# Forty unread products behind the last scattering of a two-layer trunk

## The edit

A new function `tail_products` issues matmuls on PE, and it is called once, behind `overflow`, as PE's last act. None of them waits, none sets a semaphore, and nobody reads what they leave in banks 0 and 1. `four` issues four products; the two loops issue three times two each.

```
+        def tail_products():
+
+            def four(out_, stationary, moving):
+                for t in range(4):
+                    nc.tensor.matmul(out_, stationary(t), moving(t), start=True, stop=True)
+
+            def wide(t):
+                return w_hi[:, t, 0:512]
+
+            def whole(t):
+                return hT_hi[0][:, t, :]
+
+            def halves(t):
+                return w_hi[:, 0:2, 256 * (t % 2):256 * (t % 2) + 256]
+
+            four(pb[0], whole, wide)
+            four(pb[1][0:PLACES], lambda t: hT_hi[0][:, t, 0:PLACES], wide)
+            four(pb[0], lambda t: hT_hi[0][:, 0, :], wide)
+            four(pb[1], whole, halves)
+            four(pb[0][:, 0:256], whole, lambda t: w_hi[:, t, 0:256])
+            for t in range(3):
+                nc.tensor.matmul(pb[1], w_hi[:, t, 0:P], halves(t), start=True, stop=True)
+                nc.tensor.matmul(pb[0][:, 0:256], w_lo[:, t, 0:P], w_hi[:, 0, 0:256], start=True, stop=True)
+            for t in range(3):
+                nc.tensor.matmul(pb[1], w_hi[:, t, 0:P], wide(t), start=True, stop=True)
+                nc.tensor.matmul(pb[0][:, 0:256], w_lo[:, t, 0:P], w_hi[:, 0, 0:256], start=True, stop=True)
+            four(pb[0], lambda t: w_hi[:, t, 512:512 + P], wide)
+            every = hT_hi[0].rearrange("p j t -> p (j t)")
+            four(pb[1], lambda t: every[:, t:t + 509:4], wide)
...
             route_pe(pe)
             overflow(pe, moe_pe, moe_pe(pe, 0))
+            tail_products()
```

## What the kernel has to compute

```
def _moe(h, router, w_gate, w_up, w_down):
    ...
    out = jnp.zeros((T, D), h.dtype).at[buf_tok].add((yg * buf_gate[:, None]).astype(h.dtype))
    return out.reshape(B, S, D)

def reference(...):
    ...
            h = h + _moe(_rmsnorm(h, moe_norm[i]), moe_router[i], moe_w_gate[i], moe_w_up[i], moe_w_down[i])
    return _rmsnorm(h, final_norm)
```

## The kernel as it stood

| | us |
|---|---|
| median of the runs | 1524.66 |
| lowest and highest run | 1524.54, 1525.82 |
| span of the profiled execution, first to last instruction | 1522.2 |
| PE busy | 1501.6 |
| DVE busy | 1260.4 |
| ACT busy | 1096.9 |

### Its profile

How to read it: one execution, slowest core, us unless ns; L and a number is a source line. 1 busy time by engine, 2 the same in 40 slices (tenths; PEclk the granted TensorE clock), 3 DMA queues, 4 the chain that set the end, 5 groups by cost and what they waited for, 6 DMA issues and landing times.

```text
span 1522.2 us, 22198 instructions
## 1 busy us (share of the span) xinstructions
PE 1501.6 (99%) x7296; PEld 1237.4 (81%) x7296; DVE 1260.4 (83%) x1554; ACT 1096.9 (72%) x1383; POOL 25.2 (2%) x21
## 2 busy tenths in 40 slices
PE   9999999999999989999999999999999999999997
PEld 7778888888877778888888888888888888888885
DVE  5577676666667669999999999999999999999997
ACT  6565555555567748788788888888788788788886
POOL 0000000000000000000000000000000000000000
PEclk9999999999999999999999999999999999999999
DMA  9534374565555479999999999999999999999970
GB/s 337 192 111 137 122 267 166 195 209 184 186 165 187 159 266 352 395 369 389 383 381 378 384 378 377 378 388 372 381 392 364 381 392 361 390 388 357 412 273 30
DMA packets 193225, 454.00 MB, mean 298 GB/s; under 512 B 8177, under 2 KB 12145, under 8 KB 192913
## 3 DMA queue, kind: packets, MB, share of 16 engines
q1 hardware_dynamic: 190560, 443.72, 78.4%
q0 software_dynamic: 2608, 9.57, 2.4%
HBM read 447.37 MB, written 5.90 MB: 298 GB/s over the span
## 4 chain that ended last, share of the span: by engine, by line
PE 94%; DVE 3%; ACT 2%; issue 1%; ACTq 0%; DVEq 0%
PE bank L297 26%; PE bank L299 25%; PE bank L298 25%; PE bank L1476 6%; PE bank L1478 3%; PE bank L2005 1%; DVE w_lo L310 1%; PE bank L367 1%; PE bank L795 1%; ACT w_hi L306 0%; PE bank L1451 0%; PE bank L1297 0%; PE bank L784 0%; PE bank L1772 0%; PE bank L1288 0%
## 5 line engine op out<-in xcount | busy, mean ns | idle before, releaser
L310 DVE TENSOR_TENSOR w_lo<-ring_low,w_hi 128x1024 fp32r<-128x1024 f32 (+2 forms) x442 | 532.2, 1216 | 88.6 <-ACT w_hi L306 60.6
L306 ACT ACTIVATE w_hi<-ring_low 128x1024 fp32r<-128x1024 f32 (+2 forms) x442 | 465.8, 1055 | 133.7 <-PE bank L299 126.6
L310 DVE TENSOR_TENSOR w_lo<-ring,w_hi 128x1024 fp32r<-128x1024 f32 x336 | 404.2, 1222 | 39.1 <-ACT w_hi L306 15.7
L306 ACT ACTIVATE w_hi<-ring 128x1024 fp32r<-128x1024 f32 x336 | 354.2, 1061 | 81.4 <-PE bank L299 81.4
L297 PE MATMUL bank<-w_hi,xe_hi 128*128 128x512 f32 x896 | 353.7, 395 | 0.8 <-DVE xe_lo L1757 0.6
L299 PE MATMUL bank<-w_hi,xe_lo 128*128 128x512 f32 x896 | 349.2, 390 | 0.0
L298 PE MATMUL bank<-w_lo,xe_hi 128*128 128x512 f32 x896 | 348.7, 389 | 0.0
L299 PEld LDWEIGHTS bank<-w_hi,xe_lo 128*128 128x128 f32 x896 | 168.2, 188 | 35.9
L297 PEld LDWEIGHTS bank<-w_hi,xe_hi 128*128 128x128 f32 x896 | 168.3, 188 | 34.6 <-DVE xe_lo L1757 0.8
L298 PEld LDWEIGHTS bank<-w_lo,xe_hi 128*128 128x128 f32 x896 | 168.4, 188 | 33.3
L297 PE MATMUL bank<-w_hi,hT_hi 128*128 128x512 f32 x448 | 175.8, 392 | 0.0
(11 more groups left out here) (310 smaller groups left out, 1648.0 us busy)
## 6 DMA issues: line engine op xcount, KB each, us to landing
ring<-m_gate_dram SPq DMA_DIRECT2D x72, 1024.0 KB, 6.0
ring_low<-m_down_dram SPq DMA_DIRECT2D x72, 1024.0 KB, 6.5
ring<-m_up_dram SPq DMA_DIRECT2D x56, 1024.0 KB, 6.3
ring_low<-m_up_dram SPq DMA_DIRECT2D x56, 1024.0 KB, 6.7
ring_low<-m_gate_dram SPq DMA_DIRECT2D x40, 1024.0 KB, 6.0
ring<-m_down_dram SPq DMA_DIRECT2D x40, 1024.0 KB, 6.3
ring_low<-f_gate_dram SPq DMA_DIRECT2D x14, 1024.0 KB, 5.4
ring_low<-f_up_dram SPq DMA_DIRECT2D x14, 1024.0 KB, 6.1
```

What stands on the lines that cost most here:

```text
L306: nc.scalar.activation(w_hi[:, buf, 0:width], src, ACT.Copy).then_inc(hi_ready, 1)
L310: nc.vector.tensor_tensor(w_lo[:, buf, 0:width], src, f32(w_hi[:, buf, 0:width]), ALU.subtract).then_inc(split_ready, 1)
```

## A guess before measuring

PE bounds the whole run, but norm, transfer and closing barrier set the end. First product 1515.9, products 8.14, overhang 0.16: PE empty at 1524.2, span 1524.5, 2.3 us later; 1524.66 + 2.3 = 1527.0 us, range 1525.6 to 1529.6.

## On the chip

Change in run time: +0.21%.

The changed kernel takes 1528.1 us (median of 11 runs, 1526.06 to 1529.34), against 1524.84 us for the kernel before in the same measurement. One of the 11 executions before took 5805 us; it moves that median by 0.03 us. The ratio to the kernel before is 1.0021, with a 95% interval from 1.0013 to 1.0029. In two further measurements the same kernel came out at 1528.4 us, ratio 1.0026 [1.0016, 1.0037], and at 1528.51 us, ratio 1.0025 [1.0015, 1.0034]. So it is slower by 3.3 to 3.9 us. The forecast was 1527.0 us with the range 1525.6 to 1529.6: the range holds it, and the likeliest case is 1.1 us too low. The loss in the medians is a little over the 3.05 us of "no change", but each of the three intervals also holds smaller losses, so the side of that bound isn't settled.

What follows compares the result with a forecast made beforehand.

Steps and rivals of the forecast that it cites:

- The bound: End of the program: norm, transfer and closing barrier set it before, with PE idle for 9 us; afterwards PE's drain does.
- The start of the products: Behind the last scattering: PE's branch over the unrun If body takes 3.9 us from 1511.9, first product at 1515.9.
- The products: The 40 matmuls behind the branch: 4.54 + 0.96 + 0.48 + 2.16 = 8.14 us.
- the overhang: Last product of the 40: ends 0.39 us behind its start and not 0.227, adding 0.16 us.
- The strided weight loads: Last group of four products: loads with a stride of four elements cost 0 to 0.5 us extra, taken as 0.
- The clock: Granted clock at the products: whole in the likeliest case; a fall to half after PE's idle gap got chance 0.30.
- The price of a stretch of 3.4 us: Products under 3.4 us of half clock: half of that is lost, 1.7 us.
- The argument against a fall: Around PE's gap: full 512-column products stand ahead and behind, unlike the sparse 8-column products before an earlier fall.
- the first rival: Products behind the branch: the clock falls to half for one stretch, +4.0 us, 1528.7 us; chance of a fall 0.30.
- the first part: PE's end without a clock fall: span ends at 1524.5 in place of 1522.2, 2.3 us later.
- A second page of code: Among the products: they stop for another instruction packet, at most 3 us, 1.5 in the middle, 1528.5 us; chance 0.06.
- Hidden, or left out by the build: Branch paid beside the scattering, or unread products dropped by the build: no change, 1524.7 us; chance 0.10.

Runs made afterwards that it cites:

- arm: Changed kernel with all 40 products in the arm of an If that PE falls into, further passes in its Else: 1525.03 us, ratio 1.0003 to the kernel before.
- filled: Changed kernel with 12 more 512-column products between the last scattering and the branch, the 40 still behind it: 1526.33 us, ratio 1.0013 to the kernel before.
- half: Changed kernel with only the first five groups of four, 20 products: 1524.59 us, ratio 1.0000 to the kernel before.
- late: Changed kernel with one more wait ahead of the products, for the norm's first scaled block: 1529.43 us, ratio 1.0034 to the kernel before.
- ahead: Changed kernel with all 40 products issued between the last scattering and the branch of the If: 1525.12 us, ratio 1.0005 to the kernel before.
- again2: The changed kernel itself, measured a third time, on the chip of the variant with the filled gap: 1528.51 us, ratio 1.0025 to the kernel before.

## Looking back

### Why the prediction was nearly right

**The bound.** Right. Before, the exit of SP set the end; now PE's does, and SP waits 2.3 us for it. Half of the products cost nothing that shows (ratio 1.0000).

**The start of the products.** Right. The branch took 3.6 us in place of 3.9, but began at 1512.3 in place of 1511.9, so it ended at 1515.9 where 1515.8 was foretold, and the first product came at 1515.99, forecast 1515.9. That it came out to a tenth is partly luck: the two differences nearly cancel. In the nine profiles the jump takes 3.3 to 4.6 us, and `arm` shows that it is the jump.

**The products.** Right. Forecast 8.30 us with the overhang; measured 8.40 us behind the branch (in `filled` 8.39) and 8.30 us in `arm`. The strided weight loads, bounded at 0 to 0.5 us, do take longer, and cost nothing:

```profile
L2109 PEld LDWEIGHTS bank<-w_hi,hT_hi 128*128 128x128 f32 x4 | 1.0, 310 | 0.0
L2109 PEld LDWEIGHTS bank<-w_hi 128*128 128x128 f32 x1 | 0.2, 187 | 0.0
```

A strided load is 310 ns, an ordinary one 187; the matmuls behind both groups of four span 1.10 and 1.09 us.

**The clock.** This is the step that was off. I gave the fall a chance of 0.30 and made the whole clock the likeliest case. The price of a stretch of 3.4 us was right: 1.7 us forecast, 1.6 measured. The weight was wrong: of the 30 runs of the changed kernel in three measurements, 27 have a span of 1525.6 us or more, and none of the 11 with the gap filled has one above 1525.1.

The mean clock of each run bears this out. In the nine profiles the only half-clock stretches are the one around the routing (6.8 or 10.2 us) and the one at the end, and half of their summed length, over the span, is what the mean lacks: 10.2 us give 0.997, the 10.2 + 3.4 of `half` 0.996, the 10.2 + 6.8 of `late` 0.994. All 22 runs of `filled` and `arm`, which have no gap, are at 0.997 or 0.998. Of the 30 runs of the changed kernel 8 are at 0.997 (spans 1524.2 to 1526.3), 11 at 0.996 (1525.6 to 1527.2) and 11 at 0.994 (1526.6 to 1527.8). So 22 of them had more time at half clock than the routing took in any profile. The 11 at 0.994 need some 17 us of it, and with at most 10.2 at the routing that leaves some 7 us for the end. This is an inference from means with three decimals: one run of `ahead`, without the gap, is at 0.996 too (its span, 1525.3, is the longest of its 11), and no profile shows a fall of over 3.4 us in the changed kernel. The 5 runs at 0.997 that are not short, 1526.0 to 1526.3, fit the fall of `again2`, whose profiled run is one of them.

The argument against a fall had been that dense products stand ahead of the gap and behind it. They don't protect from it: in `again2` the clock fell 0.7 us after dense products had started again. So the first rival (1528.7 us) describes the typical run, and the forecast the lucky one.

**The sum over both.** The filled kernel puts the part without the clock at 1526.33 - 1524.60 = 1.7 us and the clock's part at 1528.51 - 1526.33 = 2.2 us. The clock's part is more than the 1.6 us of one fall of 3.4 us; the runs at 0.994, 6 of the 11 of `again2`, would fit that. My 2.3 us for the first part was 0.6 high for a plain reason: it was made against one execution with a span of 1522.2, and I took the 2.5 us between that and the median of 1524.66 for time around the span. In every measurement a run's time is 1.8 to 1.9 us above its own span; the other 0.6 us were that this execution was a short one (the 27 runs of the kernel before beside `filled` have a median span of 1522.7). The foretold span of 1524.5 with 1.9 us gives 1526.4, and the filled kernel takes 1526.33. The two errors have opposite signs: 2.2 too little and 0.6 too much make the 1.6 us by which the forecast loss of 2.3 us falls short in this measurement; in the first it is 1.0 us. The first rival's 4.0 us came close to the measured 3.9 by the same luck: its first part was 0.6 too high and its clock part 0.5 too low.

**The other rivals.** A second page of code: no hole among the products in any profile, though its packet arrives with them running (at 1516.7 in the changed kernel). Hidden, or left out by the build: refuted by 40 more matmuls and by PE's drain.

**What stays open.** Whether the 0.3 to 0.5 us of `ahead` and `arm` are real. Both intervals hold 1. In `ahead` the branch's code is fetched while the output is under way, and the transfers took 4.1 us to land in place of 3.6, but that is one profile. What makes the clock fall in one run and not in the next isn't shown either: the length of the gap alone doesn't sort the profiles (2.19 and 2.72 us with a fall, 2.46 and 2.60 us without). No kernel here beats the one before; none of these edits touches the path through norm and transfer that set its end.

### What to carry to other kernels

Idle time on an engine at the end of a program need not be usable from its first microsecond: look in the queue's own instructions for a branch, and if it jumps, count from the end of the jump (here 3.6 us). Work that has to go there belongs ahead of the jump or in the arm that falls through, where the jump runs beside it (1525.1 and 1525.0 us against 1528.4 and 1528.5). And a gap of two to three microseconds on TensorE is to be priced, as seen here, with a half-clock stretch behind it: twelve useless products in the gap made a kernel 2.2 us faster.

### What the runs showed of the hardware

- A taken jump over a long body cost PE's sequencer 3.3 to 4.6 us in all nine profiles; the same kind of branch not taken 0.08 us.
- PE's sequencer ran ahead of the array by the same amount each time: in the changed kernel its drain is issued at 1520.6, when 23 of 40 products have started; in `again2`, with the clock at half, at 1522.3, with 23 started as well. So 17 products, some 34 instructions with their loads, stood issued ahead. So the jump of `ahead` and `arm` was issued at 1517.5, with products still to run until 1521.3, and was nearly or wholly covered.
- After a fall the clock was back 3.4 us later under steady products (`again2`, `half`), and 6.8 us later where the fall came in the idle gap (`late`, products from 2.2 us after the fall).
- Weight loads with a stride of four elements took 310 ns in place of 187, hidden behind 512-column matmuls; loads of 96 columns took 161 ns, and the products behind them started as far apart as the others (0.23 us).
